# Block inverse by 64 by 64 quarter products, with the second attention head's query and key projections ahead of it

### What does this kernel compute?

```python
diff = gc[..., :, None] - gc[..., None, :]
decay = jnp.where(incl, jnp.exp(jnp.where(incl, diff, 0.0)), 0.0)
L = jnp.where(strict, jnp.einsum('bhnid,bhnjd->bhnij', kb, k) * decay, 0.0)
eye = jnp.eye(C, dtype=jnp.float32)
T = lax.linalg.triangular_solve(L + eye, jnp.broadcast_to(eye, L.shape), left_side=True,
                                lower=True, unit_diagonal=True)
u = T @ vb
w = T @ (kb * jnp.exp(gc)[..., None])
...
# attention, per head: softmax of the causal scores of q and k, times v
p = jax.nn.softmax(jnp.concatenate([s_sel, s_own], axis=-1), axis=-1)
```

### What was edited?

The inverse keeps its lower and its upper diagonal 64 by 64 block of every matrix in half-width tiles (`TI`, `UH`, `LM`, `W`). The first two levels multiply quarters: one product on partitions 0 to 63, one on 64 to 127. The last level computes only the 64 by 64 block off the diagonal. At the first level the transpose is a product with the identity, by quarters; at the second one transpose of the upper block is left, at the last none. Both masks are made ahead of the loop. All 16 loads of the small blocks are issued by SyncE, those of `UH` first; ScalarE had issued 8 of them. The projections of head 1's query and key, and the turn of head 0's probabilities between them, stand ahead of the inverse; head 1's value projection, scores, `mean_squares` and gate projection follow the scan in a new order.

```diff
-    LM = at("LM", [P, H, TT, P], place["AT"])
-    W = at("W", [P, H, TT, P], place["LM"])
-    U = at("U", [P, H, TT, P], place["W"])
-    TI = at("TI", [P, H, TT, P], place["U"])
+    LM = at("LM", [P, 2, H, TT, HALF], place["AT"])
+    W = at("W", [P, H, TT, HALF], place["LM"])
+    U = at("U", [P, H, TT, P], place["LM"] + 8192)
+    inverse = at("inverse", [P, 2, H, TT, HALF], place["U"])
+    TI, UH = inverse[:, 0], inverse[:, 1]
...
-            if n == ATT_TILES + 7:
-
-                sp.wait_ge(t16_set, 1)
-                sp.dma_start(t16.rearrange("r m i j -> (r m) i j"), tblk[:]).then_inc(t16_out, 16)
+            if n == ATT_TILES + 9:
+
                 sp.wait_ge(t16_set, 2)
                 sp.dma_start(u16.rearrange("r m i j -> (r m) i j"), ublk[:]).then_inc(u16_out, 16)
-                sp.wait_ge(clear16, 2)
-                sp.wait_ge(t16_out, 16)
-                for r in range(8):
-                    rows = slice(16 * r, 16 * r + 16)
-                    sp.dma_start(TI[rows, :, :, rows].rearrange("i h t j -> i (h t) j"),
-                                 t16[r].rearrange("m i j -> i m j")).then_inc(t16_in, 16)
-            if n == ATT_TILES + 8:
+                sp.dma_start(t16.rearrange("r m i j -> (r m) i j"), tblk[:]).then_inc(t16_out, 16)
+                sp.wait_ge(clear16, 1)
+                for home, source, left, landed in ((UH, u16, u16_out, u16_in), (TI, t16, t16_out, t16_in)):
+                    sp.wait_ge(left, 16)
+                    for r in range(8):
+                        rows, inner = slice(16 * r, 16 * r + 16), slice(16 * (r % 4), 16 * (r % 4) + 16)
+                        sp.dma_start(home[rows, :, :, inner].rearrange("i h t j -> i (h t) j"),
+                                     source[r].rearrange("m i j -> i m j")).then_inc(landed, 16)
+            if n == ATT_TILES + 13:
...
+            scores(h)
+            if h > 0:
+                pe.wait_ge(ga_set, h)
+            project("ga", h, bank[3])
+            turn_values(h)
+
+        def scores(h):
+
             pe.wait_ge(qk_set, h * 2 + 2)
             if h > 0:
                 pe.wait_ge(att_vec, ATT_VEC * (h - 1) + 1)
             mm(bank[4][:, 0:P], qkT[:, 0, 0:P], qkT[:, 1, 0:P], start=True, stop=True)
             mm(bank[4][:, P:3 * P], qkT[:, 0, P:T], qkT[:, 1, :], start=True, stop=True).then_inc(score_done, 1)
-            if h > 0:
-                pe.wait_ge(ga_set, h)
-            project("ga", h, bank[3])
+
+        def turn_values(h):
...
         attend(0)
+        pe.wait_ge(qk_set, 2)
+        project("qa", 1, bank[0])
+        prob_turn(0)
+        project("ka", 1, bank[1])
...
+        pe.wait_ge(qk_set, 4)
+        pe.wait_ge(probT_set, 1)
         for j in range(GROWS):
+            widest = j == GROWS - 1
             for g in range(4):
-                pe.wait_ge(masked, 4 * j + g + 1)
+                if widest:
+                    pe.wait_ge(inv_vec, 4 + 2 * g + 1)
+                else:
+                    pe.wait_ge(masked, 4 * j + 2 * (g // 2) + 2)
+                    if j > 0:
+                        pe.wait_ge(inv_vec, g + 1)
                 if j == 0:
                     pe.wait_ge(u16_in, 8 * 16)
                 else:
-                    pe.wait_ge(inv_vec, 4 * j - 3 + g)
                     pe.wait_ge(inv_act, 8 * j - 3 + g)
                 for q in range(4):
-                    last = mm(bank[g][:, q * P:(q + 1) * P], group(LM, g, q), group(U, g, q), start=True, stop=True)
+                    out = slice(q * HALF, (q + 1) * HALF)
+                    if widest:
+                        last = mm(bank[g][0:HALF, out], group(N, g, q)[HALF:P, 0:HALF], group(U, g, q)[HALF:P, HALF:P],
+                                  start=True, stop=True)
+                    else:
+                        for rows in halves:
+                            last = mm(bank[g][rows, out], group(LM[:, j], g, q)[rows], group(UH, g, q)[rows],
+                                      start=True, stop=True)
                 last.then_inc(inv_mm, 1)
             if j == 0:
                 pe.wait_ge(t16_in, 8 * 16)
             for g in range(4):
                 pe.wait_ge(inv_act, 8 * j + g + 1)
                 for q in range(4):
-                    last = mm(bank[4 + g][:, q * P:(q + 1) * P], group(TI, g, q), group(W, g, q),
-                              start=True, stop=True)
+                    for rows in halves[0:1] if widest else halves:
+                        last = mm(bank[4 + g][rows, q * HALF:(q + 1) * HALF], group(TI, g, q)[rows], group(W, g, q)[rows],
+                                  start=True, stop=True)
                 last.then_inc(inv_mm, 1)
             for g in range(4):
-                pe.wait_ge(inv_vec, 4 * j + g + 1)
-                if j < GROWS - 1:
+                if j == 0:
+                    pe.wait_ge(inv_vec, g + 1)
                     for q in range(4):
-                        last = tr(bank[g][:, q * P:(q + 1) * P], group(U, g, q), ident)
+                        for rows in halves:
+                            last = mm(bank[g][rows, q * HALF:(q + 1) * HALF], group(UH, g, q)[rows], ident[rows, rows],
+                                      start=True, stop=True)
                     last.then_inc(inv_mm, 1)
+                elif j == 1:
+                    pe.wait_ge(inv_vec, 4 + 2 * g + 2)
+                    for q in range(4):
+                        last = tr(bank[g][0:HALF, q * HALF:(q + 1) * HALF], group(U, g, q)[0:HALF, 0:HALF],
+                                  ident[0:HALF, 0:HALF])
+                    last.then_inc(inv_mm, 1)
+                else:
+                    pe.wait_ge(inv_vec, 12 + g + 1)
...
-        for h in range(1, H):
+        pe.wait_ge(vT_set, 1)
+        project("va", 1, bank[1])
+        scores(1)
+        for n in range(4):
+            mean_squares(n)
+        prob_value(0)
+        pe.wait_ge(ga_set, 1)
+        project("ga", 1, bank[3])
+        pe.wait_ge(rms_act, 8)
+        turn_values(1)
+        for h in range(2, H):
             attend(h)
...
+        def query_key(h, n):
+
+            first = ATT_TILES + 4 * h
+            split(first + n + 4)
+            act.wait_ge(proj_done, first + n + 1)
+            if n == 0 and h > 0:
+                act.wait_ge(score_done, h)
+            A(qkT[:, n], bank[n][:, 0:T], ACT.Copy).then_inc(qk_set, 1)
+
         def attend(h):
 
             first = ATT_TILES + 4 * h
-            for n in range(2):
-                split(first + n + 4)
-                act.wait_ge(proj_done, first + n + 1)
-                if n == 0 and h > 0:
-                    act.wait_ge(score_done, h)
-                A(qkT[:, n], bank[n][:, 0:T], ACT.Copy).then_inc(qk_set, 1)
-            if h > 0:
-                prob_out(h - 1)
+            if h != 1:
+                for n in range(2):
+                    query_key(h, n)
+                if h > 0:
+                    prob_out(h - 1)
             split(first + 6)
-            if h == 0:
-                act.wait_ge(clear16, 2)
-                act.wait_ge(u16_out, 16)
-                for r in range(8):
-                    rows = slice(16 * r, 16 * r + 16)
-                    nc.scalar.dma_start(U[rows, :, :, rows].rearrange("i h t j -> i (h t) j"),
-                                        u16[r].rearrange("m i j -> i m j")).then_inc(u16_in, 16)
             act.wait_ge(proj_done, first + 3)
             if h > 0:
                 act.wait_ge(vT_turned, h)
-            A(vT[:], bank[2][:, 0:T], ACT.Copy).then_inc(vT_set, 1)
+            A(vT[:], bank[1 if h == 1 else 2][:, 0:T], ACT.Copy).then_inc(vT_set, 1)
...
+        query_key(1, 0)
+        prob_out(0)
+        query_key(1, 1)
...
+            rows = halves[0] if j == GROWS - 1 else slice(0, P)
             for g in range(4):
                 act.wait_ge(inv_mm, 12 * j + g + 1)
-                A(heads(W, g), by_head(g), ACT.Copy).then_inc(inv_act, 1)
+                A(heads(W, g)[rows], by_half(bank[g])[rows], ACT.Copy).then_inc(inv_act, 1)
             if j < GROWS - 1:
+                rows = halves[0] if j == 1 else slice(0, P)
                 for g in range(4):
                     act.wait_ge(inv_mm, 12 * j + 9 + g)
-                    A(heads(TI, g), by_head(g), ACT.Copy).then_inc(inv_act, 1)
+                    A(heads(TI, g)[rows], by_half(bank[g])[rows], ACT.Copy).then_inc(inv_act, 1)
...
-        def next_level(g, j):
-            v.tensor_tensor(heads(LM, g), heads(N, g), levels[:, 4 + j].unsqueeze(1).to_broadcast(four),
-                            ALU.mult).then_inc(masked, 1)
-
-        for g in range(4):
-            next_level(g, 0)
+        def next_level(j):
+
+            for t in range(TT):
+                for rows in halves:
+                    v.tensor_tensor(LM[rows, j, :, t], N[rows, :, t, rows],
+                                    levels[rows, 4 + j, rows].unsqueeze(1).to_broadcast([HALF, H, HALF]),
```

(79 more changed lines are left out.)

### What does the profiler show before the change?

How to read it: one execution, slowest core, us unless ns; L and a number is a source line. 1 busy time by engine, 2 the same in 40 slices (tenths; PEclk the granted TensorE clock), 3 DMA queues, 4 the chain that set the end, 5 groups by cost and what they waited for, 6 DMA issues and landing times.

```text
span 904.5 us, 14195 instructions
## 1 busy us (share of the span) xinstructions
PE 876.7 (97%) x5452; PEld 607.4 (67%) x5454; DVE 385.9 (43%) x757; ACT 315.1 (35%) x596; POOL 50.1 (6%) x29
## 2 busy tenths in 40 slices
PE   8999998999999999999999999999999999999994
PEld 8899988999999999766545454545454545454542
DVE  5799887357465555651222122122221222122215
ACT  4755554276556444431121122222121212121222
POOL 2554400000000000100000000000000000000000
PEclk9999999999999999999999999999999999999997
DMA  9866270095659765448899999999999999999951
GB/s 264 228 174 173 57 182 11 1 293 149 164 165 358 212 187 186 185 192 338 347 407 403 384 371 400 422 422 423 421 421 422 422 422 421 421 422 422 422 214 48
DMA packets 134414, 261.86 MB, mean 290 GB/s; under 512 B 14208, under 2 KB 107104, under 8 KB 109792
## 3 DMA queue, kind: packets, MB, share of 16 engines
q1 hardware_dynamic: 132192, 261.08, 78.3%
q10 hardware_dynamic: 2176, 0.13, 0.2%
HBM read 259.74 MB, written 1.44 MB: 289 GB/s over the span
## 4 chain that ended last, share of the span: by engine, by line
PE 85%; DVE 6%; ACT 2%; issue 2%; SPq 2%; DMA 1%; ACTq 0%; DVEq 0%
PE bank L887 24%; PE bank L521 23%; PE bank L926 13%; PE bank L858 8%; PE bank L866 7%; PE bank L708 1%; DVE wlo L1333 1%; PE bank L715 1%; DMA mixw<-in_w_in 1%; ACT whi L991 1%; PE bank L903 1%; PE bank L898 1%; PE bank L810 1%; PE bank L850 1%; SPq L397 1%
## 5 line engine op out<-in xcount | busy, mean ns | idle before, releaser
L887 PE MATMUL bank<-ring,xg 128*64 128x512 f32 x1024 | 225.3, 592 | 0.0
L887 PEld LDWEIGHTS bank<-ring,xg 128*64 128x64 f32 x1024 | 74.4, 137 | 144.8 <-issue 144.7
L521 PE MATMUL bank<-xhi,whi 128*128 128x256 f32 x576 | 167.8, 291 | 2.5 <-DVE wlo L1333 1.6
L521 PE MATMUL bank<-xhi,wlo 128*128 128x256 f32 x576 | 162.9, 283 | 0.0
L521 PE MATMUL bank<-xlo,whi 128*128 128x256 f32 x576 | 162.9, 283 | 0.0
L991 ACT ACTIVATE whi<-mixw 128x1024 fp32r<-128x1024 f32 x96 | 101.3, 1056 | 63.6 <-PE bank L521 55.9
L1333 DVE TENSOR_TENSOR wlo<-mixw,whi 128x1024 fp32r<-128x1024 f32 x79 | 102.5, 1303 | 43.8 <-ACT whi L991 43.7
L926 PE MATMUL bank<-ring,hidT 128*64 128x512 f32 x512 | 116.9, 598 | 1.4 <-issue 1.4
L1707 DVE SCALAR_TENSOR_TENSOR yr<-bank,wslot,yr 128x512 fp32r<-128x512 f32 x64 | 45.1, 747 | 168.9 <-ACT yr L1265 168.9
L521 PEld LDWEIGHTS bank<-xhi,whi 128*128 128x128 f32 x576 | 110.2, 191 | 4.0 <-issue 2.4
L521 PEld LDWEIGHTS bank<-xlo,whi 128*128 128x128 f32 x576 | 110.4, 192 | 0.4 <-issue 0.2
(11 more groups left out here) (277 smaller groups left out, 909.4 us busy)
## 6 DMA issues: line engine op xcount, KB each, us to landing
ring<-in_w_gate_e SPq DMA_DIRECT2D x64, 1024.0 KB, 8.4
ring<-in_w_up_e SPq DMA_DIRECT2D x64, 1024.0 KB, 10.5
ring<-in_w_down_e SPq DMA_DIRECT2D x64, 1024.0 KB, 10.0
mixw<-in_w_in SPq DMA_DIRECT2D x72, 512.0 KB, 5.2
mixw<-in_w_branch_b SPq DMA_DIRECT2D x8, 512.0 KB, 4.2
mixw<-in_w_branch_a SPq DMA_DIRECT2D x8, 512.0 KB, 3.9
mixw<-in_w_out SPq DMA_DIRECT2D x8, 512.0 KB, 4.2
x_nat<-in_x SPq DMA_DIRECT2D x2, 512.0 KB, 4.5
```

The lines of the kernel that those rows point to most:

```text
L521: last = mm(dst, left[l], right[r], start=start and n == 0, stop=stop and n == 2, skip_group_check=True)
L887: last = mm(bank[0][64 * a:64 * a + 64, :], tokens[:, k, 64 * a:64 * a + 64], ring[:, slot + 3 * a:slot + 3 * a + 2, k * FE:(k + 1) * FE], ...
```

### What were the times without the change?

| | |
|---|---|
| Median of 3 runs | 906.1 us (905.77 to 906.2) |
| The profiled execution's own time | 906.39 us |
| Its span | 904.5 us |
| TensorE matmul busy | 876.7 us (97%) |
| VectorE, ScalarE, GpSimd busy | 385.9, 315.1, 50.1 us |
| Share of the chain that ended last: TensorE, VectorE, ScalarE | 85%, 6%, 2% |
| Inverse, first product to first scan product | 138.64 to 166.35 us |

### What happened to the run time?

New time over old: 0.9948, so faster.

The changed kernel takes 900.34 us (median of 5 runs, 899.69 to 903.25) against 906.1 us (5 runs) before: ratio 0.9948, 95% interval 0.9935 to 0.9961. It is faster by 5.8 us; 11.6 us were forecast. The profiled execution took 903.25 us, its span is 901.5 us.

The account below looks back on a forecast made before the run. TensorE was taken to bound the kernel, so savings reach the end one for one: 10.2 + 2.6 - 1.0, about 11.8 us off 906.1 us. Predicted 894.5 us, between 890.5 and 900.5.

Parts of the forecast that it names:

- 10.2 for the inverse: Eight stages of products and transposes up to the scan: 17.5 us instead of 27.7, so 10.2 us saved.
- 2.6 for the covered waits: Ahead of the inverse: moved projections cover 3.1 us of waits and the blocks' landing, about 0.5 us eviction stays; gain 2.6.
- 1.0 lost behind the scan: Where the second head's softmax meets the normalisation behind the scan: about 1 us of new stall.
- The size of the quarter products: In the inverse: quarters pair on opposite array quarters, 2.0 us a stage; levels take 6.0, 4.9 and 3.6 us.
- The clock: Around the inverse: low clock, suggested by the long first stage, stays low through many short stalls only if the kernel slows.
- the case of a slower kernel: In the inverse: quarters don't pair, small passes cost extra, clock stays low; inverse about 32 us, kernel 908 us; slower: 0.05.
- The move of the two projections: Head 1's projections (2.87 us each) only move ahead of the inverse, covering waits: 2.6 us gained, less about 1 us stall.
- The wait for the last eviction ahead of the inverse: Between the moved projections and the inverse: about 0.5 us for the projections' eviction stays.
- VectorE and the handovers: In the inverse: VectorE's updates, split in smaller pieces, and the handovers add about 3 us.

### Why was the prediction right in direction and twice too large?

The forecast was a gain of 11.6 us (a sum of 11.8: 10.2 for the inverse, 2.6 for the covered waits, 1.0 lost behind the scan). Measured were 5.8 us, and 4.3 us in a second set of runs. The main cause of the shortfall is outside the products: the shorter and sparser work of TensorE let its clock fall to half for longer than before (around the inverse for 13.6 and 10.2 us in two profiles, 3.4 before), and TensorE once ran out of instructions because their fetch stood behind weight tiles. With the tiles held back and TensorE kept busy in one stretch of waits, the same quarter products made the kernel 10.9 us faster than before (894.55 against 905.45 us). Holding the tiles gained 3.5 us by the medians (901.66 to 898.16); keeping TensorE busy gained 3.8 us more in the traces.

**The size of the quarter products: right.** The forecast had two products of 64 by 64 run at the same time on opposite quarters of the array, at 2.0 us a stage. A paired stage takes 64 passes in 1.87 us, 29 ns each; at the last level, which has single quarters, 29 passes take 1.83 us or 1.70, about 60 ns each. So two diagonal quarters run side by side. The Trainium skill's page "TensorEngine Tiling (Array Packing)", section "Gotcha 1: PSUM Pressure", says that different row tiles cannot access one PSUM bank at the same time. The trace shows no such loss: both quarters of a pair write one bank here, on different partitions, in the 1.87 us. The measurement decides. With the two disturbances taken away the inverse lasts 17.9 us, against 17.5 forecast and 27.7 before.

**The clock: the step that failed.** The sum took full clock for every stage, and gave low clock only to the case of a slower kernel. Before, between the first head's attention and the end of the scan, the granted clock was below full only in the inverse's first stage (0.72 from 138.6 to 143.9 us). After, it was 0.58 from 150.4 to 153.4 us behind the gap, and 0.50, which is 1.2 GHz, from 163 to 170.8 us. The first fall is in one of two profiles of the changed kernel, and what decides it stays open. The second is in each of the four profiles of quarter products that have no other work in the waits, for 10.2 us each time. Ahead of it TensorE waited three times for VectorE's additions, which come in eight pieces of 0.42 us, and had only short transposes between them. With the loads held back, eight 128 by 128 products put there kept the clock at 1.00 and cut the stretch from the inverse's start to the scan's product of `R` and `U` from 29.6 to 25.8 us: 3.8 us. Of these, 1.7 lay in the scan, which the change doesn't touch (its first stage 3.75 against 2.02 us).

**The instruction fetch: missing from the sum.** After seven passes of the first level's transposes TensorE stood still for 2.66 us, 2.2 in a second profile, with no semaphore to wait for. Its next block of 16 KB of instructions moved only when four weight tiles had drained, 4.3 and 3.9 us after the inverse's first product; with these loads held until the inverse's products were done, it moved after 2.0 us, 0.2 us of the gap was left, and the kernel took 898.16 us instead of 901.66. The stretch shortened by 1.7 us against the second profile and by 3.6 us against the first, in which the clock had fallen behind the gap as well. Two parts of the change met here: the quarters bring nearly four times the passes in a given time (29 ns a pass, 112 before), and the new order put four weight tiles into just that time. The old inverse in the new order, with the same tiles in flight (DMA share 0.75), had no gap. The Trainium skill's page "Runtime: NRT & Kernel Launch", section "Instruction fetch mechanics", says that the sequencer fetches the next block of 16 KiB over a DMA queue of its own while it executes the current one, which is mostly hidden. The trace agrees on the block and the queue (one packet of 16 KB on queue 8); here the fetch was not hidden.

**The move of the two projections: right in total, its terms off both ways.** The waits covered less the stall behind the scan were put at 1.6 us; the old inverse in the new order gained 2.4 us (903.49 against 905.91). Of these, 1.5 lay in the inverse itself, 26.2 us instead of 27.7, as its first stage no longer ran at a low clock (3.81 us against 5.23). The forecast had that gain too, but in the 10.2 us of the quarter products; so about 0.9 us is left for the terms put at 1.6. The wait for the last eviction ahead of the inverse was put at 0.5 us and measured 1.7: ScalarE splits a weight tile for 1.06 us before it copies the projection out of its bank. With the copy first it was 0.7 us. The stall behind the scan was put at 1 us and measured 0.8.

**VectorE and the handovers: right as a total.** They were put at 3 us over the inverse. In the 17.9 us of the inverse without gap and low clock, the products and transposes take 14.6 us, which leaves 3.3, most of it the second level's waits. The additions of the second level alone hold TensorE for 1.2 us in the changed kernel; their greater price was the clock.

What stays open: the medians give the held tiles 3.5 us and the trace 1.7 to 3.6, depending on where the clock falls; a clock fall of 3.4 us somewhere between 367 and 398 us comes and goes between runs of the same kernel and moves the total by about 1 us. Work in the waits without holding the loads was not run, so what it is worth by itself in the changed kernel is not shown.

### What carries over to other kernels?

When a change makes TensorE's instructions shorter, price three things besides the passes: the granted clock of the stages behind any stretch where TensorE will now wait, the instructions it uses up per microsecond against what DMA is doing in the same time, and the stages that another engine will now pace. Look at the clock column of the windows well past the code that changed: here 1.9 us of the loss lay in the scan (9.9 us against 7.9 before), with its instructions unchanged. Keep bulk loads away from a stretch of short instructions, and read a wait marked "issue" together with the instruction queue's packets. Count a slow stage under one term only: the low clock of the old first stage went with the reordering, and the sum had it under the smaller products.

### What did the runs show of the hardware?

- Two 64 by 64 float32 products on diagonal quarters, into one PSUM bank, run side by side: 29 ns a pass against about 60 ns for one quarter at a time.
- A gap of 2.2 to 2.7 us on TensorE came from an instruction block of 16 KB that moved only once 512 KB loads (289 GB/s, DMA share 1.19) had drained. From the start of the block's packet to TensorE's next instruction it was 2.3 to 2.5 us in all three profiles that show a gap (148.0 to 150.4, 146.7 to 149.1, and with the loads held 145.0 to 147.3).
- The clock fell to 0.50 though the records count TensorE as busy for most of the time before: in the changed kernel 2.79 of the 4.00 us from 156 to 160 us. With the loads held back, eight products of no use, four passes in 0.64 us to each group, held it at 1.00 and were repaid with 3.8 us.
- The profile named VectorE's mask as what released the first product; moving a ScalarE split took 1.0 of the 1.7 us away.
